# Gate/up projection of the second block with tokens as rows, its product turned by TensorE, and norm vectors loaded inside the down stage

## The diff under test

The gate/up projection uses kind "T". ScalarE takes Silu straight out of the gate tile's PSUM banks into `g_rows`; VectorE multiplies it with the up tile's banks into `p_rows`; TensorE turns this product with eight 128x128 transposes at the second chunk of the next pair (for the last pair, of `down2`) into the up tile's banks, and ScalarE copies that to `hid`. The loads of the norm vectors and the table load of `down2` and of `down3` stand ahead of the fourth chunk's split of the first down tile and not ahead of the first's.

```diff
+        g_rows = ln_flat[:, 0:4 * S].rearrange("p (t n) -> p t n", t=2)
+        p_rows, p_rows_r = (v[:, 4 * S:8 * S].rearrange("p (t n) -> p t n", t=2) for v in (ln_flat, ln_r))
...  TensorE
+            def turn_hidden(it):
+                u = 1 - plan["gu"].u0
+                pe.wait_ge(staged, turn_count("gu", 0) + it)
+                for e in range(4):
+                    for h in range(2):
+                        o = ps[:, 2 * u + e // 2, (e % 2) * S + h * P:(e % 2) * S + (h + 1) * P]
+                        last = pe.transpose(o.bitcast(F32R), p_rows_r[:, h, e * P:(e + 1) * P], ident_r[:])
+                last.then_inc(turned, 1)
...
+                    if behind_pair is not None:
+                        late = lambda t: None if first or u != sec.u0 else (1, lambda: behind_pair(it - 1))
...
-            project_opening("gu", kind="wide")
+            project_opening("gu", kind="T", behind_pair=turn_hidden)
             pe.wait_ge(h_primed, AHEAD)
-            project("down2", "T", hidden, norm=LATE)
+            project("down2", "T", hidden, norm=LATE, late=lambda t: None if t else (1, lambda: turn_hidden(plan["gu"].n // 2 - 1)))
...  ScalarE
+            def hidden_out(it):
+                u = 1 - plan["gu"].u0
+                act.wait_ge(turned, turn_count("gu", 0) + it)
+                act.activation(hid[:, ds(4 * it, 4) if not isinstance(it, int) else slice(4 * it, 4 * it + 4), :],
+                               ps[:, 2 * u:2 * u + 2, :].rearrange("p a (b s) -> p (a b) s", b=2), ACT.Copy).then_inc(tile_free[u], 1)
...
-                    splits(sec, u, it, before=opening(t))
-                    act.wait_ge(tile_done[u], sec.tiles[u] + it + 1)
+                    def pair_out(c):
+                        if c == 2:
+                            hidden_out(it - 1)
+                    first = isinstance(t, int) and t == 0
+                    splits(sec, u, it, before=opening(t) if first else pair_out if u == sec.u0 else None)
                     if u == sec.u0:
-                        act.wait_ge(tile_free[1 - u], sec.tiles[1 - u] + it)
-                    cross_half(u ^ sec.u0)
-                    if u == sec.u0:
-                        act.wait_ge(tile_free[u], sec.tiles[u] + it + 1)
-                        act.activation(f_sg[:, 0], f_sg[:, 0], ACT.Silu).then_inc(gate_silu, 1)
+                        act.wait_ge(tile_done[u], sec.tiles[u] + it + 1)
+                        act.activation(g_rows, ps[:, 2 * u:2 * u + 2, :], ACT.Silu).then_inc(tile_free[u], 1)
...
-            u, count = plan["gu"].taken(plan["gu"].n - 1)
-            act.wait_ge(tile_free[u], count)
-            load_ln(I["ln2_g_2"], I["ln2_b_2"])
-            root_table()
-            pass_by("down2", hidden=True, unroll=True, norm=True)
+            def norm_of_two(c):
+                if c == 2:
+                    hidden_out(plan["gu"].n // 2 - 1)
+                if c == 3:
+                    u, count = plan["gu"].taken(plan["gu"].n - 1)
+                    act.wait_ge(tile_free[u], count)
+                    load_ln(I["ln2_g_2"], I["ln2_b_2"])
+                    root_table()
+            pass_by("down2", hidden=True, unroll=True, norm=True, before=norm_of_two)
...
-            act.wait_ge(hid_ready, sec.n)
-            load_ln(I["ln2_g_3"], I["ln2_b_3"])
-            root_table()
-            pass_by("down3", hidden=True, unroll=True, norm=True)
+            def norm_of_three(c):
+                if c == 3:
+                    act.wait_ge(hid_ready, hid_end)
+                    load_ln(I["ln2_g_3"], I["ln2_b_3"])
+                    root_table()
+            pass_by("down3", hidden=True, unroll=True, norm=True, before=norm_of_three)
...  VectorE
-                    halves = whole(u ^ sec.u0, t + 1)
-                    if u == sec.u0:
-                        halves.then_inc(tile_free[u], 1)
-                    else:
-                        halves.then_inc(up_whole, 1)
-                        dve.wait_ge(up_whole, it + 1)
-                        dve.wait_ge(gate_silu, it + 1)
-                        tt(hid[:, ds(4 * it, 4), :], f_sg[:, 0], f_sg[:, 1], ALU.mult).then_inc(tile_free[u], 1)
+                    if u != sec.u0:
+                        dve.wait_ge(tile_done[u], sec.tiles[u] + it + 1)
+                        dve.wait_ge(tile_free[sec.u0], sec.tiles[sec.u0] + it + 1)
+                        tt(p_rows, g_rows, ps[:, 2 * u:2 * u + 2, :], ALU.mult).then_inc(staged, 1)
```

More of the change, by code:

```diff
@@ L77 @@
 TURNS += [("cvg0", 1), ("cvg1", 1), ("z", 0), ("z", 1)]
+TURNS += [("gu", i) for i in range(D_FF2 // TW)]
 TURNS += [(name, t) for name, count in (("qi", 1), ("qkc", 2), ("qka", 3), ("om", 2)) for t in range(count)]
@@ L734, in turn_z, with project_opening @@
                 turn("z", t, lambda h, e: z_tok_r[:, t, h, e * P:(e + 1) * P])
+            def turn_hidden(it):
[6 more added lines that the diff above has]
+                last.then_inc(turned, 1)
             def turn_out(t):
                 turn("om", t, lambda h, e: e_gate_r[:, t, h, e * P:(e + 1) * P], 3)
-            def project_opening(name, normed=True, side=None, kind="F", late=lambda t: None):
+            def project_opening(name, normed=True, side=None, kind="F", late=lambda t: None, behind_pair=None):
                 sec, base = plan[name], n.now(xTp_used)
@@ L749, in project_opening @@
                     transpose_x(range(4), normed)
-                for t, u, it in tiles_of(pe, sec, side is not None or kind == "T", opens=True):
+                for t, u, it in tiles_of(pe, sec, side is not None or kind == "T" and behind_pair is None, opens=True):
                     first = isinstance(t, int) and t == 0
+                    if behind_pair is not None:
+                        late = lambda t: None if first or u != sec.u0 else (1, lambda: behind_pair(it - 1))
                     pe.wait_ge(tile_free[u], sec.tiles[u] + it)
@@ L1387, in splits, with pass_by @@
                             next(side)
-            def pass_by(*names, hidden=False, unroll=False, side=None, every=1, norm=False):
+            def pass_by(*names, hidden=False, unroll=False, side=None, every=1, norm=False, before=None):
                 for name in names:
@@ L1393, in pass_by @@
                         last = norm and t == plan[name].n - 1
-                        splits(plan[name], u, it, hidden, side=side, every=every, final=hidden and last, normed=last)
+                        splits(plan[name], u, it, hidden, before=before if t == 0 else None, side=side, every=every,
+                               final=hidden and last, normed=last)
                         if (name, 0) in TURNS:
@@ L1908, in _ @@
                    .then_inc(hid_ready, 1)
-            act.wait_ge(hid_ready, sec.n)
-            load_ln(I["ln2_g_3"], I["ln2_b_3"])
-            root_table()
-            pass_by("down3", hidden=True, unroll=True, norm=True)
+            hid_end = sec.n
+            def norm_of_three(c):
[4 more added lines that the diff above has]
+            pass_by("down3", hidden=True, unroll=True, norm=True, before=norm_of_three)
             ln_root(1)
@@ L2972, in _ @@
                 splits(plan["up3"], u, it, before=opening(t, "up3"))
-                whole(u ^ plan["up3"].u0, plan["gu"].n + t + 1).then_inc(tile_free[u], 1)
+                whole(u ^ plan["up3"].u0, t + 1).then_inc(tile_free[u], 1)
             layer_norm("down3", hidden=True, ends=True)
```

## The computation

```python
# second block, D_FF = 5632
gu = jnp.einsum('bsd,df->bsf', x, w_gate_up[l])          # 2048 -> 2 * 5632
hid = jax.nn.silu(gu[..., :D_FF]) * gu[..., D_FF:]
ffn = jnp.einsum('bsf,fd->bsd', hid, w_down[l])          # 5632 -> 2048
x = layer_norm(alpha * x + ffn, ln2_g[l], ln2_b[l])
...
# third block, D_FF_3 = 8192
h = jnp.square(jax.nn.relu(jnp.einsum('bsd,df->bsf', x, w_up[l])))
x = layer_norm_3(ALPHA * x + jnp.einsum('bsf,fd->bsd', h, w_down[l]), ln2_g[l], ln2_b[l])
```

## Where the time went without the edit

| | |
|---|---|
| time, median of 3 runs | 3435.08 us (3434.66 to 3436.2) |
| the profiled execution's own time | 3436.87 us |
| its span | 3435.1 us |
| granted TensorE clock, mean | 0.997 |
| TensorE (PE) busy | 3399.1 us, 99% |
| its weight loads (PEld) busy | 2916.7 us, 85% |
| VectorE (DVE) busy | 2210.2 us, 64% |
| ScalarE (ACT) busy | 1645.8 us, 48% |
| chain that ended last | PE 91%, DVE 6%, ACT 1% |
| DMA | mean 177 GB/s |

### Its profile

How to read it: one execution, slowest core, us unless ns; L and a number is a source line. 1 busy time by engine, 2 the same in 40 slices (tenths; PEclk the granted TensorE clock), 3 DMA queues, 4 the chain that set the end, 5 groups by cost and what they waited for, 6 DMA issues and landing times.

```text
span 3435.1 us, 45908 instructions
## 1 busy us (share of the span) xinstructions
PE 3399.1 (99%) x18052; PEld 2916.7 (85%) x18052; DVE 2210.2 (64%) x2890; ACT 1645.8 (48%) x1942; POOL 6.3 (0%) x9
## 2 busy tenths in 40 slices
PE   8999999999999999999999999999999999999998
PEld 7887888888888998888888888898889888888887
DVE  6777655555568987665555567777666644456766
ACT  4445544444444444544444455543545454555554
POOL 0000000000000000000000000000000000000000
PEclk9999999999999999999999999999999999999999
DMA  6555566666655522556666666655556566565554
GB/s 195 150 169 150 157 196 201 193 196 205 217 176 162 160 87 74 195 170 188 183 194 187 187 213 193 185 154 168 151 144 209 165 188 195 188 204 196 194 192 158
DMA packets 324237, 608.73 MB, mean 177 GB/s; under 512 B 28317, under 2 KB 42655, under 8 KB 322792
## 3 DMA queue, kind: packets, MB, share of 16 engines
q1 hardware_dynamic: 317704, 587.46, 56.3%
q10 hardware_dynamic: 6368, 19.01, 1.4%
HBM read 604.29 MB, written 2.10 MB: 177 GB/s over the span
## 4 chain that ended last, share of the span: by engine, by line
PE 91%; DVE 6%; ACT 1%; issue 1%; DMA 0%; SPq 0%; ACTq 0%; DVEq 0%
PE ps L625 20%; PE ps L627 20%; PE ps L626 20%; PE ps L660 16%; PE ps L668 8%; DVE arena L1932 2%; DVE w_lo L1926 1%; DVE xtok L1932 1%; PE ps L1179 1%; PE ps L1198 1%; DVE arena L1926 1%; DMA ring<-in_w_in 0%; PE ps L640 0%; PE ps L1195 0%; PE ps L880 0%
## 5 line engine op out<-in xcount | busy, mean ns | idle before, releaser
L1926 DVE TENSOR_TENSOR w_lo<-ring,w_hi 128x1024 fp32r<-128x1024 f32 (+2 forms) x1136 | 1366.3, 1209 | 1021.3 <-ACT w_hi L1371 842.4
L1371 ACT ACTIVATE w_hi<-ring 128x1024 fp32r<-128x1024 f32 (+2 forms) x1136 | 1182.8, 1047 | 1478.9 <-PE ps L625 1097.2
L625 PE MATMUL ps<-w_hi,x_both 128*128 128x512 f32 (+1 forms) x1568 | 616.9, 393 | 1.3 <-DVE w_lo L1926 1.2
L660 PE MATMUL ps<-x_both,w_hi 128*128 128x512 f32 x2432 | 609.8, 393 | 0.7
L627 PE MATMUL ps<-w_hi,x_both 128*128 128x512 f32 (+1 forms) x1568 | 602.7, 384 | 0.0
L626 PE MATMUL ps<-w_lo,x_both 128*128 128x512 f32 (+1 forms) x1568 | 602.3, 384 | 0.0
L660 PEld LDWEIGHTS ps<-x_both,w_hi 128*128 128x128 f32 x2432 | 437.2, 189 | 81.0 <-DVE x_both L1926 1.6
L668 PEld LDWEIGHTS ps<-x_both,w_lo 128*128 128x128 f32 x2432 | 331.3, 190 | 23.2
L625 PEld LDWEIGHTS ps<-w_hi,x_both 128*128 128x128 f32 x1568 | 295.7, 189 | 62.0 <-issue 11.7
L627 PEld LDWEIGHTS ps<-w_hi,x_both 128*128 128x128 f32 x1568 | 295.6, 189 | 55.8
L668 PE MATMUL ps<-x_both,w_lo 128*128 128x256 f32 x2432 | 339.5, 282 | 0.0
(11 more groups left out here) (361 smaller groups left out, 3266.7 us busy)
## 6 DMA issues: line engine op xcount, KB each, us to landing
ring<-in_w_in SPq DMA_DIRECT2D x416, 512.0 KB, 3.7
ring<-in_w_down SPq DMA_DIRECT2D x216, 512.0 KB, 4.5
ring<-in_w_gate_up SPq DMA_DIRECT2D x176, 512.0 KB, 3.9
ring<-in_w_up SPq DMA_DIRECT2D x128, 512.0 KB, 4.2
ring<-in_w_out SPq DMA_DIRECT2D x64, 512.0 KB, 4.5
ring<-in_w_branch SPq DMA_DIRECT2D x36, 512.0 KB, 4.3
ring<-in_w_in SPq DMA_DIRECT2D x48, 384.0 KB, 3.2
ring<-in_w_o SPq DMA_DIRECT2D x32, 512.0 KB, 4.6
```

The costliest lines, as they stand in the source:

```text
L625: first = pe.matmul(out, left[0], right[0], start=start, stop=False)
L660: first = pe.matmul(ps[:, at + e, :], w_hi[:, s, k, e * P:(e + 1) * P], x_both[:, c * CH + k].rearrange("p h s -> p (h s)"), start=(c == 0 ...
L1371: last = act.activation(w_hi[:, s, :, 0:width], ring[:, s, :, 0:width], ACT.Copy)
L1926: return dve.tensor_tensor(o, a, b, op)
```

## A guess before measuring

The prediction took TensorE to bound the kernel where the change acts, so its instruction stream sets the gain: 12.8 - 7.9 + 2.0 = 6.9 us, giving 3428.2 us, range 3425.0 to 3431.5.

## On the chip

The edit hardly moved the run time (-0.23%).

The changed kernel took 3428.88 us (3427.3 to 3430.71), the kernel before, timed beside it, 3436.32 us (3434.62 to 3438.81), 19 runs each. The ratio is 0.9977, with a 95% interval of 0.9971 to 0.9984: 7.4 us or 0.23% faster. The interval, 0.16% to 0.29%, lies on both sides of the 0.2% at which the prediction put its lines.

What follows compares the result with a forecast made beforehand.

Steps and rivals of the forecast that it cites:

- the 0.2% at which the prediction put its lines: Whole kernel: chances 0.50 for faster by over 0.2%, 0.43 for within 0.2%, 0.07 for slower by over 0.2%.
- TensorE bounds the stage, and work taken from ScalarE and VectorE gives nothing: Gate/up stage: TensorE never waits for weights; dropping cross-half copies, additions and a Silu in place from other engines gains nothing.
- The row form saves 0.07 us on each of 176 chunks, 12.8 us: Gate/up stage: 12 matmuls take 2.72 us a chunk against 2.79 us in the wide form, gaining 12.8 us.
- Eight transposes cost 0.65 to 0.75 us, 7.9 us in all: TensorE, after each of 11 pairs: an added group of eight transposes costs 0.65 to 0.75 us, some 7.9 us in all.
- The product is ready when TensorE comes to the transposes: VectorE's product takes about 1.2 us from the up tile's end; the transposes stand 2.7 us later, so it should be ready.
- The way to a slower kernel that the prediction named: Product behind another weight split on VectorE: TensorE waits about 1.0 us more at each of 11 groups, kernel near 3439 us.
- The later norm loads give back the 2.0 us that TensorE waited: Start of both down stages: ScalarE splits the first weights at once, so TensorE's two waits, 2.0 us together, all come back.

## Afterwards

### Why the prediction was nearly right, with two of its terms too small

The main cause of the measured 7.4 us (3436.32 to 3428.88 us) is that the gate/up projection runs the same columns through TensorE in fewer, longer matmuls. With the transposes left out, the stage took 481.96 us in the row form (kind "T", tokens as rows, 12 matmuls a chunk) where the wide form (16 matmuls a chunk) took 494.87 us, 12.9 us less; eleven groups of transposes take 8.3 us of that back, and the later norm loads give 2.6 us. That makes 7.2 us.

**TensorE bounds the stage, and work taken from ScalarE and VectorE gives nothing.** Right, and shown. A third form of the stage, with neither the reading of cross halves nor transposes but with 24 matmuls of 256 columns a chunk, had the least work on both engines (VectorE 89.5 of 200 us, where the kernel before has 103.4) and was the slowest: 3448.14 us, 10.7 us over the kernel before. Fewer matmuls also means fewer weight loads, one for each, and no run tells the two apart.

**The row form saves 0.07 us on each of 176 chunks, 12.8 us.** Right: 12.9 us. The two rounded steps, 2.79 and 2.72 us, give only 12.3 us, and a long stretch is needed to see the rest: from 1721.90 to 1830.84 us lie 39 wide chunks, 2.793 us each, which makes 12.9 us. Where the 0.07 us lie can be read from the first two of these lines of the kernel before, in its timeline on TensorE:

```profile
1720.95 1.12 PE L668 MATMUL ps<-x_both,w_lo 128*128 128x256 f32 x8
1721.90 2.00 PE L660 MATMUL ps<-x_both,w_hi 128*128 128x512 f32 x8
...
1830.84 2.00 PE L660 MATMUL ps<-x_both,w_hi 128*128 128x512 f32 x8
```

The eight short matmuls run 0.95 us from their first to the next long one, 0.119 us each, where half of a 512-column step would be 0.113 us: 0.04 us too much. The eight long ones ahead of them make up the rest of the 2.79 us, 1.84 us, against 1.81 us for eight steps of 0.2267 us: 0.03 us. That is lost in the first five of them, 0.234, 0.235, 0.229, 0.232 and 0.231 us; the last three are 0.227, 0.226 and 0.227 us, the pace of the row form, though here the weights are stationary and there they are moving. The Trainium skill says on its page "Perfetto Trace Analysis", under "Matmuls", that larger matmuls are more efficient than smaller ones when possible; the traces agree, with 2.72, 2.79 and 2.88 us for the same 6144 columns in 12, 16 and 24 matmuls (the last is 24 x 0.120 us).

**Eight transposes cost 0.65 to 0.75 us, 7.9 us in all.** Somewhat too small. Leaving them out took 7.55 us from ten groups in the stage and 0.76 us from the one in the down stage: 0.755 us each, 8.3 us together. The next matmul came 0.63 us later, as forecast, and the twelve matmuls behind it lost 0.10 to 0.12 us more, and nothing after them. Both were in the rows that the prediction read, 0.63 us and 2.84 for 2.72 us, whose sum is 0.75 us; its range began at 0.65 us and its total took some 0.72 us a group, without a reason for less than 0.75.

**The product is ready when TensorE comes to the transposes.** Right: it ends 1.2 to 1.3 us ahead of each of the eleven groups, and TensorE never waits for it. The way to a slower kernel that the prediction named, the product standing behind another weight split, would have cost some 1.0 us at each group. It did not occur, but a wait is near: with the groups one chunk earlier TensorE waited 1.4 us at each of eleven, 15.4 us, lost 17.8 us in the two stages, and the kernel took 3447.03 us, slower than before by 9.6 us.

**The later norm loads give back the 2.0 us that TensorE waited.** Too small a term. With them alone in the kernel before, the down stage of the second block went from 240.85 to 239.39 us and that of the third from 362.03 to 360.9 us, 2.6 us. The list of waits has only the idle time, 1.2 and 0.8 us. This is the first of the two in the timeline of the kernel before:

```profile
1986.85 0.39 PE L627 MATMUL ps<-w_hi,h_lo 128*128 128x512 f32 x1
1988.40 0.50 PE L625 MATMUL ps<-w_hi,h_hi 128*128 128x512 f32 x1 [1.17 <-DVE h_lo L1926]
1988.74 0.40 PE L626 MATMUL ps<-w_lo,h_hi 128*128 128x512 f32 x1
```

The idle time counts from the end of a matmul of 0.39 us, but the next one usually starts 0.23 us after its start. So the step of 1.55 us lost 1.32 us and not 1.17, and the step behind it, 0.34 us, lost 0.11 us more. In the third block the same two steps lost 0.97 and 0.11 us. That makes 2.5 us; the last 0.1 us were not taken apart.

The two misses, 0.4 us too little cost and 0.6 us too little gain, nearly cancel, and that is luck: the sum came out at 6.9 us, where the touched stages gave 7.2 and the medians 7.4. The forecast time of 3428.2 us was counted from 3435.08 us; beside the changed kernel the kernel before took 3436.32 us, so the time came out 0.7 us above the forecast though the gain was larger than forecast.

### What to carry to other kernels

Where TensorE never waits, count its instructions for the same columns, and price each kind by the distance between starts in a stretch of this same kernel: the layout with the fewest and longest matmuls may pay for the transposes that it needs, here 12.9 us against 8.3. Put a transpose at least as far behind its producer as that takes, since one chunk of 2.7 us decided between 7 us faster and 10 us slower. A list of waits understates what a wait costs: 2.0 us of listed waits gave 2.6 us back, and 15.4 us of them cost 17.8. Before a long stage, look for loads and table loads that stand ahead of the first work of the stage and can stand a few chunks later: that gave a third of this gain for a few moved lines.

### What the runs showed of the hardware that was not expected

- With 256-column matmuls, each with a weight load of its own, the weight loads were busy for all of the 200 us from 1700 to 1900 us, and a step was 0.120 us; with 512 columns they were busy 83% of the time and a step was 0.2267 us. The Trainium skill's page "Perfetto Trace Analysis", under "Identifying the Most-Contended Engine", advises to judge how close TensorE is to its peak by the share of peak FLOP/s reached and the busy share of its weight loads, and not by that of its matmuls. The traces agree that the matmuls' share tells nothing, 100% in all three forms of the stage. The weight loads show 100%, 88% and 83% with 24, 16 and 12 matmuls a chunk, in the order of the stage's time: for the same columns the form with the busiest weight loads was the slowest, so a high share was no sign of a good form here.
- A group of eight 128-column transposes costs 0.755 us, more than its 0.63 us up to the next matmul. The first step behind it is 0.30 us, some following ones are 0.23 to 0.24 us, and within twelve matmuls the pace of 0.2267 us is back.
- Untouched stages differ between profiled executions by up to 2.3 us: the third block up to its output projection took 398.75 us in the trace of before and 396.4 to 398.0 us in the others, the mixers of the second block took 407.61 us in the trace of before and 405.9 to 406.1 us in the five others, the output projection behind them 89.8 to 89.9 us in four and 91.4 us in two. The kernel before with the norm loads alone moved has the same code up to the down stage of the second block, and took 405.9 us for these mixers and 91.4 us for that projection where the kernel before took 407.6 and 89.9, so it is not the code. In one place the cause is in the trace: before the conversion of `kif_hi` one of four small DMA issues on ScalarE's queue took 1.32 us where the five others show 0.45, and TensorE's wait for `kif_lo` was 1.1 us and not 0.3. For the others none was found. A difference of 1 to 2 us between two spans can come from there; the length of the touched stage is the safer measure.
